# A two-layer decoder step on one core: the expert products as three one-pass products of high parts and remainders

## The diff under test

Each chunk of expert weights gets a high part (fp32r, made by ScalarE into one of four places `m_hi`) and a remainder, subtracted in place of the raw chunk: by VectorE for the eight up chunks and for down chunks 0, 2, 4, 6, by GpSimd for down chunks 1, 3, 5 (`by_pool`). The ring has eight places for raw chunks, shared by up and down. Tokens (`t_hi`, `t_lo`), gathered tokens (`g_hi`, `g_lo`), hidden (`f_hi`, `f_lo`) and output (`y_hi`, `y_lo`) get high parts by ScalarE and remainders too; those of the gathered tokens come from a second gather over `t_lo`. Up and down make three fp32r products for each fp32 one, the scatter two (`selT` is exact). `selT` is made one expert at a time, behind up chunk 1. The two gathers for expert e+1 stand before and behind the transposes of e, which now go to pair 0. Loops are written out. The diff, cut:

```diff
+EU = DC + EC
+MUNIT = 2 * EW
+MRAW = (6, 7, 8, 9, 10, 11, 4, 5)
+MHI = (0, 1, 2, 3)
+SCATTER_AFTER = ((), (0, 1), (2,), (3,), (4,), (5,), (6, 7), ())
...
+        t_hi = rounded("t_hi", "work", 0, NRT, D)[0:RT]
+        t_lo = rounded("t_lo", "work", NRT * D, NRT, D)[0:RT]
...
+        m_raw = [ringf[:, p * MUNIT:(p + 1) * MUNIT] for p in MRAW]
+        m_lo = [rounded(f"m_lo{n}", "ring", p * MUNIT, MUNIT) for n, p in enumerate(MRAW)]
+        m_hi = [rounded(f"m_hi{n}", "ring", p * MUNIT, MUNIT) for n, p in enumerate(MHI)]
...
+        def by_pool(i):
+            return i >= DC and (i - DC) % 2 == 1
+        def low_made(n):
+            e, i = divmod(n, EU)
+            per = sum(by_pool(j) for j in range(EU))
+            before = sum(by_pool(j) for j in range(i + 1))
+            if by_pool(i):
+                return m_lo_pool, per * e + before
+            return m_lo_ready, (EU - per) * e + i + 1 - before
...
-            for k in range(DC):
-                wait_main((k * 2 * EW, (k + 1) * 2 * EW))
-                load_up(0, k, up_full[k])
-            for f in range(EC):
-                wait_main((DC * 2 * EW + f * D, DC * 2 * EW + (f + 1) * D))
-                load_down(0, f, down_full[f])
-            with sp.Fori(1, NE) as e:
-                for k in range(DC):
-                    sp.wait_ge(up_used, DC * e + (k + 1 - DC))
-                    load_up(e, k, up_full[k])
-                for f in range(EC):
-                    sp.wait_ge(down_used, EC * e + (f + 1 - EC))
-                    load_down(e, f, down_full[f])
+            for n in range(NE * EU):
+                e, i = divmod(n, EU)
+                r = n % len(MRAW)
+                if n < len(MRAW):
+                    wait_main((MRAW[r] * MUNIT, (MRAW[r] + 1) * MUNIT))
+                else:
+                    sp.wait_ge(m_used, n - len(MRAW) + 1)
+                src = up_d[e * DC + i] if i < DC else down_d[e * EC + i - DC]
+                sp.dma_start(m_raw[r][:, 0:m_width(n)], src).then_inc(m_full[r], 16)
...
+            for n in range(NE * EU):
+                if by_pool(n % EU):
+                    r, h, w = n % len(MRAW), n % len(MHI), m_width(n)
+                    pool.wait_ge(m_hi_ready, n + 1)
+                    nc.gpsimd.tensor_tensor(m_lo[r][:, 0:w], m_raw[r][:, 0:w], m_hi[h][:, 0:w].bitcast(F32),
+                                            ALU.subtract).then_inc(m_lo_pool, 1)
...
+                    last = nc.scalar.copy(t_hi[:, t, u * 512:(u + 1) * 512], pairs[t % 2][0:RT, u, :])
+                last.then_inc(t_hi_copied, 1)
...
+            def unit_high(n):
+                if n >= NE * EU:
+                    return
+                r, h, w = n % len(MRAW), n % len(MHI), m_width(n)
+                act.wait_ge(m_full[r], 16 * (n // len(MRAW) + 1))
+                if n >= len(MHI):
+                    act.wait_ge(m_used, n - len(MHI) + 1)
+                nc.scalar.copy(m_hi[h][:, 0:w], m_raw[r][:, 0:w]).then_inc(m_hi_ready, 1)
...
+            for n in range(4):
+                unit_high(n)
+            copy_tokens_high(0)
+            copy_tokens_low(0)
+            for e in range(NE):
+                for n in range(4, 11):
+                    unit_high(EU * e + n)
                 silu(e)
-                copy_tokens(e + 1)
-                copy_hidden(e)
-                copy_output(e)
-            silu(NE - 1)
-            copy_hidden(NE - 1)
-            copy_output(NE - 1)
+                unit_high(EU * e + 11)
+                if e + 1 < NE:
+                    copy_tokens_high(e + 1)
+                hidden_high(e)
+                if e + 1 < NE:
+                    copy_tokens_low(e + 1)
+                for n in range(12, EU + 3):
+                    unit_high(EU * e + n)
+                output_high(e)
+                unit_high(EU * e + EU + 3)
...
+            def tokens_low(t):
+                dve.wait_ge(t_hi_copied, t + 1)
+                v.tensor_tensor(t_lo[:, t, :], pairs[t % 2][0:RT, :, :].rearrange("p a b -> p (a b)"),
+                                t_hi[:, t, :].bitcast(F32), ALU.subtract).then_inc(xtr_copied, 1)
...
+            tokens_low(0)
...
+            tokens_low(1)
+            tokens_low(2)
...
+            def unit_low(n):
+                if n >= NE * EU or by_pool(n % EU):
+                    return
+                r, h, w = n % len(MRAW), n % len(MHI), m_width(n)
+                dve.wait_ge(m_hi_ready, n + 1)
+                v.tensor_tensor(m_lo[r][:, 0:w], m_raw[r][:, 0:w], m_hi[h][:, 0:w].bitcast(F32), ALU.subtract
+                                ).then_inc(m_lo_ready, 1)
...
+            def hidden_low(e):
+                for u in range(2):
+                    n = 4 if u == 0 else EC - 4
+                    dve.wait_ge(f_hi_ready, 2 * e + (u + 1))
+                    v.tensor_tensor(f_lo[:, 4 * u:4 * u + n, :],
+                                    pairs[0][:, u, 0:n * CAP].rearrange("p (a b) -> p a b", a=n),
+                                    f_hi[:, 4 * u:4 * u + n, :].bitcast(F32), ALU.subtract).then_inc(f_lo_ready, 1)
+            def output_low(e):
+                for u in range(2):
+                    dve.wait_ge(y_hi_ready, 2 * e + (u + 1))
+                    v.tensor_tensor(y_lo[:, u * 512:(u + 1) * 512], pairs[2][:, u, :],
+                                    y_hi[:, u * 512:(u + 1) * 512].bitcast(F32), ALU.subtract).then_inc(y_lo_ready, 1)
...
             make_pick(0)
-            copy_gates(0, first=True)
+            copy_gates(0)
+            for n in range(3):
+                unit_low(n)
             for e in range(NE):
-                dve.wait_ge(pbc_done, e + 1)
-                v.tensor_scalar(selT[:, e, :], pairs[2][:, e % 2, 0:T], cst[:, C_SLOT:C_SLOT + 1], None,
-                                ALU.is_equal).then_inc(selT_ready, 1)
-            dve.wait_ge(gath_done, 2)
-            make_pick(1)
-            hidden(0)
-            copy_gates(1)
-            with dve.Fori(1, NE - 1) as e:
-                dve.wait_ge(gath_done, 2 * e + 2)
-                make_pick(e + 1)
-                add_output(e - 1)
+                if e + 1 < NE:
+                    make_pick(e + 1)
+                for k in range(DC):
+                    if k:
+                        unit_low(EU * e + k + 2)
+                    if e:
+                        for m in SCATTER_AFTER[k]:
+                            add_output(e - 1, m)
+                    if k == 1:
+                        place(e)
+                unit_low(EU * e + 10)
                 hidden(e)
-                copy_gates(e + 1)
-            add_output(NE - 2)
-            hidden(NE - 1)
-            add_output(NE - 1)
+                if e + 1 < NE:
+                    copy_gates(e + 1)
+                unit_low(EU * e + 11)
+                hidden_low(e)
+                for n in range(12, EU + 3):
+                    unit_low(EU * e + n)
+                output_low(e)
+            for m in range(DC):
+                add_output(NE - 1, m)
...
+            def gather(tokens, to, done):
                 for k in range(DC):
                     for t in range(NRT):
-                        last = mm(banks[k // 4][:, (k % 4) * CAP:(k % 4 + 1) * CAP], xtok[:, t, k * P:(k + 1) * P],
+                        last = mm(to[k // 4][:, (k % 4) * CAP:(k % 4 + 1) * CAP], tokens[:, t, k * P:(k + 1) * P],
                                   pick[:, t, :], start=(t == 0), stop=(t == NRT - 1))
                     if k % 4 == 3:
-                        last.then_inc(gath_done, 1)
-            def up(e, scatter=False):
+                        last.then_inc(done, 1)
...
+            def up(e):
                 for k in range(DC):
+                    n = EU * e + k
+                    hi, lo = m_hi[n % len(MHI)], m_lo[n % len(MRAW)]
                     if k % 4 == 0:
-                        pe.wait_ge(xg_copied, 2 * e + (k // 4 + 1))
-                    pe.wait_ge(up_full[k], 16 * e + 16)
+                        pe.wait_ge(g_hi_copied, 2 * e + (k // 4 + 1))
+                    pe.wait_ge(m_hi_ready, n + 1)
                     for x in range(2):
                         for u in range(2):
-                            last = mm(pairs[x][:, u, 0:HW], xg[:, k, :],
-                                      up_slot[k][:, x * EW + u * HW:x * EW + (u + 1) * HW],
-                                      start=(k == 0), stop=(k == DC - 1))
-                    last.then_inc(up_used, 1)
-                    if scatter:
-                        scatter_chunk(e - 1, k)
-            def scatter_chunk(e, m, more_tokens=True):
+                            c = x * EW + u * HW
+                            mm(pairs[x][:, u, 0:HW], g_hi[:, k, :], hi[:, c:c + HW], start=(k == 0), stop=False)
+                    if k == 0:
+                        pe.wait_ge(g_lo_copied, 2 * e + 2)
+                    for x in range(2):
+                        for u in range(2):
```

(85 more changed lines are left out.)

109 lines of the change are left out of this document (62 added, 47 removed).

## What the kernel has to compute

```python
def moe_ffn(x, w_router, w1, w3, w2):          # x: tokens x 1024
    probs = softmax(x @ w_router)               # 8 experts
    top_p, top_i = top_k(probs, 2); top_p /= sum(top_p)
    gates = sum(one_hot(top_i, 8) * top_p)
    y = 0
    for e in range(8):                          # w1, w3: 1024 x 896, w2: 896 x 1024
        y = y + gates[:, e] * ((silu(x @ w1[e]) * (x @ w3[e])) @ w2[e])
```

## Baseline

| what | value |
|---|---|
| median of 3 runs | 1177.8 us (1176.47 to 1179.75) |
| span of the profiled execution, first to last instruction | 1174.8 us (no time of its own beyond the span is given; the median of the runs is 3.0 above it) |
| TensorE busy | 1013.6 us, 86% |
| VectorE, ScalarE, GpSimd busy | 426.3, 234.3, 300.8 us |
| mean granted clock of TensorE | 0.888 |
| expert stage, first up product to last scatter | about 762.6 to 1156.6 us |

### Its profile

How to read it: one execution, slowest core, us unless ns; L and a number is a source line. 1 busy time by engine, 2 the same in 40 slices (tenths; PEclk the granted TensorE clock), 3 DMA queues, 4 the chain that set the end, 5 groups by cost and what they waited for, 6 DMA issues and landing times.

```text
span 1174.8 us, 12359 instructions
## 1 busy us (share of the span) xinstructions
PE 1013.6 (86%) x4931; PEld 750.6 (64%) x4931; DVE 426.3 (36%) x705; ACT 234.3 (20%) x323; POOL 300.8 (26%) x130
## 2 busy tenths in 40 slices
PE   2738878859999699699999987899999999999995
PEld 1524325759999699399998866655555555555542
DVE  2999994153393400592232242300100101001013
ACT  2000002223342232546321211101101011010102
POOL 0664353047586576375210000000000000000000
PEclk9869578979999899899776588599999999999998
DMA  9408000023454343435330006176575755757301
GB/s 351 155 1 81 1 0 17 26 76 144 175 183 164 122 144 144 162 120 204 126 108 1 19 32 268 77 244 207 194 265 198 267 192 195 271 198 263 133 1 40
DMA packets 39594, 163.44 MB, mean 139 GB/s; under 512 B 12600, under 2 KB 13896, under 8 KB 32000
## 3 DMA queue, kind: packets, MB, share of 16 engines
q1 hardware_dynamic: 25632, 148.91, 35.9%
q10 hardware_dynamic: 11392, 4.88, 3.0%
q0 software_dynamic: 2528, 9.06, 2.2%
HBM read 156.55 MB, written 6.29 MB: 139 GB/s over the span
## 4 chain that ended last, share of the span: by engine, by line
PE 66%; DVE 13%; issue 11%; POOL 5%; ACT 3%; ACTq 1%; DVEq 0%; POOLq 0%
PE pair L1568 17%; PE pair L1600 8%; PE bank L1555 4%; PE bank L1254 4%; POOL w_lo L473 4%; PE bank L1255 4%; PE bank L1256 4%; PE bank L1284 3%; PE bank L1582 3%; PE pair L1254 2%; PE pair L1255 2%; PE pair L1256 2%; PE pair L1417 2%; DVE xn L809 2%; PE pair L1429 1%
## 5 line engine op out<-in xcount | busy, mean ns | idle before, releaser
L473 POOL TENSOR_TENSOR w_lo<-ring,w_hi 128x2048 fp32r<-128x2048 f32 x45 | 208.8, 4645 | 163.3 <-ACT w_hi L588 163.3
L1568 PE MATMUL pair<-ring,work 128*128 128x448 f32 x512 | 204.4, 545 | 0.0
L1568 PEld LDWEIGHTS pair<-ring,work 128*128 128x128 f32 x512 | 98.3, 192 | 84.0 <-issue 79.5
L1202 DVE TENSOR_TENSOR xT<-xT,bank 128x280 f32<-128x280 f32 x64 | 28.6, 446 | 293.0 <-PE bank L1582 292.9
L1254 PE MATMUL pair<-x_hi,w_hi 128*128 128x280 f32 x352 | 103.3, 293 | 18.2 <-DVE x_lo L1005 17.6
L1256 PE MATMUL pair<-x_hi,w_lo 128*128 128x280 f32 x352 | 102.9, 292 | 0.0
L1255 PE MATMUL pair<-x_lo,w_hi 128*128 128x280 f32 x352 | 102.9, 292 | 0.0
L1600 PE MATMUL pair<-ring,work 128*128 128x512 f32 x224 | 99.7, 603 | 3.1 <-issue 2.8
L588 ACT CAST w_hi<-ring 128x2048 fp32r<-128x2048 f32 x45 | 85.5, 1904 | 66.4 <-PE bank L1256 46.9
L1284 PE MATMUL bank<-work,ring 128*128 128x280 f32 x288 | 73.7, 419 | 6.8 <-DVE work L1126 3.5
L1254 PEld LDWEIGHTS pair<-x_hi,w_hi 128*128 128x128 f32 x352 | 66.8, 190 | 18.9 <-issue 18.9
(11 more groups left out here) (294 smaller groups left out, 1533.4 us busy)
## 6 DMA issues: line engine op xcount, KB each, us to landing
ring<-in_main SPq DMA_DIRECT2D x58, 1024.0 KB, 4.8
ring<-in_up SPq DMA_DIRECT2D x64, 896.0 KB, 4.6
ring<-in_down SPq DMA_DIRECT2D x56, 512.0 KB, 4.5
work<-in_sgla POOLq DMA_DIRECT2D x8, 512.0 KB, 4.8
out_glas<-work POOLq DMA_DIRECT2D x8, 512.0 KB, 2.9
xT<-in_xT ACTq DMA_DIRECT2D x1, 1120.0 KB, 5.3
out_yT<-xn ACTq DMA_DIRECT2D x8, 140.0 KB, 1.9
work<-in_cblk ACTq DMA_DIRECT2D x1, 512.0 KB, 6.3
```

Of the source, the lines that this page charges most:

```text
L473: nc.gpsimd.tensor_tensor(w_lo[i % 3][:, :, :], ring[:, i % RAW, :].rearrange("p (t m) -> p t m", m=P), w_hi[i % 3][:, :, :].bitcast(F32), ...
L1202: v.tensor_tensor(xT[:, m, :], xT[:, m, :], banks[m % 2][:, 0:T], ALU.add).then_inc(x_ready, 1)
L1568: last = mm(pairs[x][:, u, 0:HW], xg[:, k, :], up_slot[k][:, x * EW + u * HW:x * EW + (u + 1) * HW], start=(k == 0), stop=(k == DC - 1))
```

## A guess before measuring

Bound by TensorE's columns, feeders hidden: 49.2 us per expert becomes 40.0. Start -1.2, expert 0 -8.0, six periods -55.2, up(7) -5.8, end -3.0 make -73: span 1101.5, plus 3.0 gives 1104.5 us, range 1088 to 1152.

## On the chip

New time over old: 0.9414, so faster.

The changed kernel takes **1111.7 us** (median of 4 runs, 1104.2 to 1112.4) against 1177.3 for the kernel before: a ratio of 0.9414 [0.9381, 0.9448], 5.9% less. The forecast was 1104.5, with a range to 1152. The profiled execution took 1112.37 with a span of 1110.2, so 2.2 lie around the span.

The account below looks back on a forecast made before the run.

Parts of the forecast that it names:

- stalls beside the transposes: TensorE's idle before the transposes (0.75) and before down (0.39) filled by the split gather: -1.14 us per expert.
- place product and wait for y_lo: Slot row product moves into up, +0.47, behind a wait for the output's remainder, +0.5 us per expert.
- I carry pass + 0.012 to other widths: One-pass fp32r products cost their pass plus a fixed 0.012 us: 0.198 at 448 columns, 0.225 at 512.
- The gather at 0.12: 48 narrow fp32r gather products at 0.12 us each, 5.76 against 5.4 per expert: +0.36.
- Rival 1: Narrow fp32r gather products gain nothing from their type (0.225 each), 5.0 us more per gather: 1150 us; chance 0.30.
- The exclusion of VectorE and GpSimd: Their work charged as never side by side: 36.7 us per expert, under TensorE's 40, 3 us to spare.
- Weights: Expert weight loads with SP 8 chunks ahead, landing in 4.6 us: cost nothing, cover about 1 us in down.
- rival 3: Weights late: eight slots at 266 GB/s give 41.4 us per expert, time 1115; chance 0.06.
- Start: Before up(0): added remainder waits +4.5, slower gather and copies, loop of eight place products gone; sum -1.2 us.
- End: From up(7) on: up(7) -5.8 us, then down, output remainder and last scatters -3.0.
- Rival 4: Slower: TensorE, waiting for remainders in 15 chunks, is granted 1.2 GHz in the loop; 1203 us at share 0.4; chance 0.03.
- the likeliest case: The forecast itself, 1104.5 us with expert periods of 40.0, given the remaining chance of 0.48.

Follow-up runs that it names:

- the 64-column run: Changed kernel with the gather of the remainders moving 64 columns instead of 128; ratio 0.9385 to the kernel before.
- the six-places run: Changed kernel with six ring places for raw weight chunks instead of eight; 1150.9 us, ratio 0.9741 to the kernel before.

## Looking back

### Why the prediction came out

It was right in sign and cause, and near in size; 7 us of 66 were off. Part of the nearness is luck, since single steps missed by up to 1 us per expert in both directions. Its steps, for an undisturbed expert:

| step | predicted | measured |
|---|---|---|
| up | -5.03 | -4.4 |
| down | -2.64 | -2.2 |
| scatter | -1.71 | -1.7 |
| gather, 48 products | +0.36 | 0.0 |
| stalls beside the transposes | -1.14 | -1.1 |
| place product and wait for y_lo | +0.97 | +0.75 |
| wait before pick | 0 | -0.7 |
| sum | -9.2 | -10.0 |

The measured column is the difference of the starts in the two timelines; the 0.6 that its lines leave of -10.0 are the shorter transposes (0.71 for 0.99), a tenth in the gate products and rounding.

- **"I carry pass + 0.012 to other widths"** failed. The 280-wide product keeps its 0.128, but 448 columns take 2.463/12 = 0.205 for 0.198, and 512 take 9.86/42 = 0.235 for 0.225. What lies over the columns grows with them, 0.011, 0.018 and 0.021, so nearly a tenth at each width and no fixed start. A single width of the earlier trace rows couldn't tell the two apart, and I should have kept both. It cost 1.0 per expert.
- **The gather at 0.12** was close to 0.113, the half fp32 product that I had named among the nearest rows. The lower end of 0.065 was out of reach, since not the columns set the pace (the 64-column run). Rival 1 fell with the first timeline.
- **"The wait of 0.7 before the next pick stays, since the last two adds still follow the last scatters"** failed, by a misreading of the order. Before, the last scatter product stood behind up's last chunk, so pick waited for its add. SCATTER_AFTER ends with (6, 7) behind chunk 6 and nothing behind chunk 7: the last chunk's 2.47 us now lie over the last two adds (868.36, above the pick at 870.88). Pick's row has no wait in the loop. This was in the diff to be read.
- **The exclusion of VectorE and GpSimd** was right to be charged, and its exemption can now be read. In the kernel after:

```profile
866.57 2.92 POOL L542 TENSOR_TENSOR m_lo<-ring,m_hi 128x1024 fp32r<-128x1024 f32 x1 [21.52 <-ACT m_hi L779]
...
873.00 2.37 POOL L542 TENSOR_TENSOR m_lo<-ring,m_hi 128x1024 fp32r<-128x1024 f32 x1 [3.51 <-ACT m_hi L779]
```

```profile
866.00 1.22 DVE L1271 TENSOR_TENSOR m_lo<-ring,m_hi 128x1024 fp32r<-128x1024 f32 x1
868.36 0.80 DVE L1303 TENSOR_TENSOR xT<-xT,bank 128x280 f32<-128x280 f32 x2 [1.14 <-PE bank L1715]
...
872.10 1.15 DVE L1284 SCALAR_TENSOR_TENSOR work<-pair,work 128x896 f32<-128x896 f32 x1 [1.52 <-ACT work L795]
```

The two adds with an input in PSUM take 0.40 each in the middle of a GpSimd remainder (866.57 to 869.49), as long as alone. The remainders with both inputs in SBUF don't overlap: GpSimd's 2.92 contains the 0.65 for which VectorE's 866.00 one still ran. That is what the Trainium skill says (SBUF — State Buffer, "SBUF: two separate sides"), which names only VectorE instructions with two SBUF inputs, or in a two-port mode, as those that a GpSimd one locks out. By it the spare was about 8 us rather than 3, and the run with GpSimd's share on VectorE agrees in that nothing was tight.
- **VectorE's waits for y_lo**: 0.5 predicted. The weight load waited 3.4/7 = 0.5, of which the running product hid most: TensorE's own wait was 1.0 in all seven together.
- **Weights**: cost nothing, as forecast, but not as reckoned. Loads of up landed in 7.9 us where I carried the 4.6 of the earlier trace rows; why was not tested. The cover of 1 us in down was then gone, and ScalarE waits 11.4 us in the loop for them. TensorE has no wait for a high part in that view, so the high parts made ahead took it up. With the six-places run in view, rival 3 was nearer than its 0.06.
- **Start**: -2.5 for -1.2. The added waits are there (1.77, and 2.34 of remainders in VectorE's chain); taking them out gave 3.7, where I had put 4.5.
- **End**: -4.1 for -8.8. Of the 4.7 that is missing, 1.1 lie in up(7), 0.5 at its transposes, 1.0 in down(7), 1.0 in the last scatters and 1.2 in the final normalisation, which no edit touched. Over the whole end the granted clock was lower, which goes with that but doesn't divide it:

```profile
1044.00:1110.00 66.00, 48.65 (x198) 39.41 (x196) 36.80 (x45) 26.51 (x30) 7.67 (x3) 0.80 0.37 140
```

and in the kernel before, from up(7) on:

```profile
1105.00:1174.00 69.00, 53.32 (x148) 28.05 (x146) 13.65 (x26) 9.30 (x17) 0.00 (x0) 0.93 0.10 35
```

- **Rival 4**, the clock, was the part that I mispriced. I gave it 0.03 and tied it to TensorE's waits for remainders. It came in miniature, in two ways. The fall in the loop, some 5 us, had no wait ahead of it. Those at the end had one, the first behind the wait for up(7)'s hidden, which in expert 7 no gather fills:

```profile
1069.89 1.75 PE L1721 MATMUL pair<-cst,work 128*128 128x128 f32 x7 [2.26 <-DVE work L1284]
```

The clock is 0.50 from about 1070 to 1076. The same wait, 2.23 to 2.27, is in all 14 profiled executions, both of the kernel before included, and in 12 of them the clock fell at its end or within about 2 us of it. As I had tied it, to a wait for a remainder, the six-places run shows it, at y_lo.

Against the forecast span of 1101.5 the profiled one is 8.7 longer: +4.1 ahead of the router, -1.3 at the start, +0.5 in expert 0, +0.6 in the six periods (0.8 less in each than forecast, and one fall of 5.4 from up start to up start) and +4.7 at the end. The median stands 1.5 above the profiled span where I carried 3.0, so it is only 7.2 over. So the likeliest case held, with its sizes wrong by a few microseconds each way and the clock left out.

### What to carry to other kernels

Before splitting an fp32 product into three one-pass ones, count by column width: wide products gain (here 18% at 448 and 512 columns, 45% where two do for one at 280), products of 128 columns gain nothing, since something other than their columns sets their pace (perhaps the weight load, which no run varied); leave those in fp32 and split their result instead, which here was also the fastest version. When an engine becomes shorter, look at the lead of the loads that it had: eight places were enough and six cost 41 us, the falls of the clock behind the new waits included. A piece of work given to an idle engine is worth only what its old engine was late by, and here that was nothing.
